# Modulation vectors from unsplit chunks in column tiles, scale first, context later

## What was changed

The shift and scale vectors and three more (gate 1, shift 2, scale 2) are made by TensorE from unsplit C chunks, 40 in all. Their host layout is cut in quarters of 256 columns, so one chunk holds four 128-row blocks of one quarter, and `mod_product` sends the four products, stationary 128 x 32, to four 32-partition parts of one PSUM bank. The parts are summed when the rows are turned into columns (`sel`, `ones`), or spread over the partitions by a product with ones. Only the last gate remains a sum of VectorE, from 8 M chunks in the MLP. The scale's eight chunks are loaded first, then the shift's; the context is loaded after u3, and normed, turned and modulated while u and q are projected. The transposes of x are scaled as they leave PSUM, and the shift is added with the rounding to `hi`. Of the other 24 chunks two stand behind each q tile, and 4, 6 and 6 behind k0, k1 and k2. The inverse counts are still issued ahead of tile k3 (`H[11]` now), and `window` is as it was.

```diff
-    s = [("w_mod_c", j, 1024, "C" if j in WHOLE else "H") for j in range(16)]
-    h = [("w_in_u", j, 1024, "H") for j in range(4)] + [("w_in_q", j, 1024, "H") for j in range(4)]
-    h += [("w_in_k", j, 1024, "H") for j in range(4)] + [("w_in_v", j, 1024, "H") for j in range(4)]
-    m = [("w_mod_r", j, 1024, "M") for j in range(32)]
-    s += h[:11]
+    c = [("w_mod_p", j, 1024, "C") for j in range(40)]
+    u, q, k, v = ([("w_in_" + name, j, 1024, "H") for j in range(4)] for name in "uqkv")
+    s = c[0:12] + u[0:1] + c[12:14] + u[1:2] + c[14:16] + u[2:4]
+    for j in range(4):
+        s += q[j:j + 1] + c[16 + 2 * j:18 + 2 * j]
+    s += k[0:1] + c[24:28] + k[1:2] + c[28:34] + k[2:3] + c[34:40] + k[3:4] + v
+    s += [("w_out", j, 1024, "H") for j in range(8)]
+    m = [("w_mod_r", j, 1024, "M") for j in range(8)]
...
+                if n == CH_AT["w_in_q", 0]:
                     e.dma_start(cx, t["ctx"].rearrange("(i p) d -> p i d", p=P)).then_inc(s_cx, 16)
-                if n == H[N_SPLIT + 11]:
+                if n == H[11]:
                     e.dma_start(big[:, 10432:11456], t["invcnt"].partition_broadcast(P)).then_inc(s_inv, 16)
-                if n == H[N_SPLIT + 13]:
+                if n == H[13]:
...
+            def mod_part(v):
+
+                e.wait_ge(s_whole, 8 * v + 8)
+                if v == 2:
+                    e.wait_ge(s_rowT, 1)
+                if v == 3:
+                    e.wait_ge(s_ss1, 8)
+                if v == 4:
+                    e.wait_ge(s_rowT, 2)
+                e.activation(part[v][:, 0:512], ps[MODB[v]][:, :], ACT.Copy).then_inc(s_rowA, 1)
+
+            def first_turned(p):
+
+                e.wait_ge(s_mod, 2)
+                e.wait_ge(s_xTp, p + 1)
+                for k in (2 * p, 2 * p + 1):
+                    e.activation(xT[:, k, 0:L], ps[4 + p][:, (k % 2) * L:(k % 2 + 1) * L], ACT.Copy,
+                                 scale=A1[:, 2 * k:2 * k + 1]).then_inc(s_xTa, 1)
+
...
             first_norm(0)
             first_norm(1)
-            split(4)
+            mod_part(0)
+            first_turned(0)
+            first_turned(2)
+            split(1)
+            mod_part(1)
+            e.wait_ge(s_mod, 3)
+            e.wait_ge(s_xTa, 4)
+            for k in range(KT):
+                if k == 2:
+                    e.wait_ge(s_xTd, 2)
+                if k == 6:
+                    e.wait_ge(s_xTd, 4)
+                e.activation(Th[:, k, 0:L], xT[:, k, 0:L], ACT.Identity,
+                             bias=modc[:, 2 * k:2 * k + 1]).then_inc(s_Th1, 1)
+            split(3)
...
+                if g == 2:
+                    ctx_turned(0)
+                    ctx_turned(1)
+                if g == 3:
+                    ctx_turned(2)
+                    ctx_turned(3)
+                split(h + RING)
             for a in range(4):
                 h = CH["w_in_q", a]
-                split_by(2, h + AHEAD)
-                modulated(1, 4 + a)
                 e.wait_ge(s_used, h + 1)
-                e.activation(qT[:, a, :], ps[a][:, 0:L], ACT.Copy, scale=0.125).then_inc(s_q, 1)
+                e.activation(qT[:, a, :], ps[ROT[a]][:, 0:L], ACT.Copy, scale=0.125).then_inc(s_q, 1)
+            mod_part(2)
+            split(CH["w_in_k", 1])
...
             first_sum(0)
             first_sum(1)
-            split(2)
             first_scaled(0)
+            first_scaled(1)
+            mod_part(0)
+            e.wait_ge(s_rowT, 1)
+            e.wait_ge(s_sc1b, 1)
+            e.tensor_tensor(pairs(A1), pairs(ps[0][:, 0:16]), twice(sc1b), ALU.add).then_inc(s_mod, 1)
+            e.wait_ge(s_mod, 1)
+            e.tensor_tensor(pairs(A1), pairs(A1), twice(col("g_mix")), ALU.mult).then_inc(s_mod, 1)
+            first_turned(1)
+            first_turned(3)
...
 
             for a in range(4):
-                split(CH["w_in_k", a] + AHEAD)
                 window(a)
+                if a == 2:
+                    mod_part(3)
+                    mod_part(4)
+                split(CH["w_in_k", a] + 2)
+            e.wait_ge(s_rowT, 4)
+            for v, dst, b in ((3, sh2, "b_sh2"), (4, sc2, "b_sc2")):
+                e.tensor_tensor(dst, ps[4][:, 8 * (v - 3):8 * (v - 2)], col(b), ALU.add).then_inc(s_mcol, 1)
+            e.wait_ge(s_mcol, 2)
+            e.scalar_tensor_tensor(out=A2, in0=sc2, scalar=1.0, in1=col("g_mlp"), op0=ALU.add,
+                                   op1=ALU.mult).then_inc(s_A2, 1)
             for j in range(4):
                 split(CH["w_in_v", j] + AHEAD)
 
...
-                if 2 <= n < 10 and sum_at[0] < 24:
-                    sum_mod()
...
+            def mod_product(n):
+
+                v, quarter, kh = n // 8, n % 8 // 2, n % 2
+                at, bank, c0 = C[n], MODB[v] + quarter // 2, quarter % 2 * L
+                e.wait_ge(s_raw[at % RAW], lands(at))
+                if n % 8 == 0 and v == 2:
+                    e.wait_ge(s_mod, 2)
+                if n % 8 == 0 and v == 3:
+                    e.wait_ge(s_mod, 3)
+                    e.wait_ge(s_xTa, 12)
+                if n % 8 == 0 and v == 4:
+                    e.wait_ge(s_rowA, 3)
+                    e.wait_ge(s_rowD, 3)
+                for j in range(4):
+                    k = 4 * kh + j
+                    w = sil[:, k, 0:32] if v < 2 else sil[:, k, 1:33]
+                    m = e.matmul(ps[bank][32 * j:32 * j + 32, c0:c0 + L], w, raw[at % RAW][:, j * L:(j + 1) * L],
+                                 start=(kh == 0), stop=(kh == 1))
+                m.then_inc(s_whole, 1)
+
+            def mod_turned(v, bank, c0, rhs):
+
+                w = rhs.shape[1]
+                e.wait_ge(s_rowA, v + 1)
+                e.wait_ge(s_rowD, v + 1)
+                for j in range(KT):
+                    m = e.matmul(ps[bank][:, c0 + w * j:c0 + w * (j + 1)], part[v][:, j * P:(j + 1) * P], rhs, start=True,
+                                 stop=True)
+                m.then_inc(s_rowT, 1)
...
+                mod_product(n)
+                if 4 <= n < 8:
+                    turn_rows(0, n - 4, n)
+                if n == 9:
+                    mod_turned(0, 0, 0, col("sel"))
+            mod_turned(1, 2, 0, col("sel"))
...
+                if g == 2:
+                    e.wait_ge(s_mod, 3)
+                    turn_rows(1, 0, 2)
+                    turn_rows(1, 1, 3)
             for a in range(4):
-                wstat(CH["w_in_q", a], a, 0, L)
+                e.wait_ge(s_u, a + 1)
+                wstat(CH["w_in_q", a], ROT[a], 0, L)
+                if a == 0:
+                    turn_rows(1, 2, 2)
+                    turn_rows(1, 3, 3)
+                for n in range(16 + 2 * a, 18 + 2 * a):
+                    mod_product(n)
             e.wait_ge(s_T1, 16)
             for a in range(4):
-                e.wait_ge(s_u, a + 1)
+                e.wait_ge(s_q, a + 1)
                 wstat(CH["w_in_k", a], ROT[a], 0, 512)
-            e.wait_ge(s_q, 4)
+                for n in range((24, 28, 34, 40)[a], (28, 34, 40, 40)[a]):
+                    mod_product(n)
+            e.wait_ge(s_const, 1)
+            e.wait_ge(s_k, 1)
+            mod_turned(3, 4, 0, ones[:, 0:1])
+            mod_turned(4, 4, 8, ones[:, 0:1])
...
-                if n in (16, 17):
-                    mod_row_sum(n - 15)
-                if n == 18:
-                    mod_col(1)
-                    mod_col(2)
...
+def _quarters(w):
+
+    return np.ascontiguousarray(w.reshape(2, 4, P, 4, L).transpose(3, 0, 2, 1, 4).reshape(8, P, 1024))
```

More of the change, by code:

```diff
@@ L28 @@
 _at = 0
-for _name, _n in [("ident", 128), ("cc", 16), ("b_sh1", 8), ("b_sc1", 8), ("b_sh2", 8), ("b_sc2", 8),
+for _name, _n in [("ident", 128), ("cc", 16), ("sel", 2), ("b_sh1", 8), ("b_sc1", 8), ("b_sh2", 8), ("b_sc2", 8),
                   ("g_mix", 8), ("g_mlp", 8), ("pool_scale", 4), ("g_ffn1", 8), ("g_mix2", 8), ("g_ffn2", 8),
@@ L80, in stream_plan @@
             s.append(("w_mlp_in_rows", f, 1024, "H") if f < 4 else ("w_mlp_in", f - 4, 1024, "H"))
-        if n >= 16 and n % 2 == 0 and mi < 32:
+        if n >= 16 and n % 2 == 0 and mi < 8:
             s.append(m[mi])
@@ L160, in build @@
         inv = big[:, 10432:11456].rearrange("p (g w) -> p g w", g=4)
-        acc = [big[:, 0:1024], big[:, 1024:2048], big[:, 10432:11456], big[:, 0:1024]]
+        acc = big[:, 1024:2048]
+        flat = [PT[i][:, :, :].rearrange("p a b -> p (a b)") for i in range(2)]
+        part = [flat[0], acc, flat[0], flat[1], acc]
         srcs = [x[:, 0, :], x[:, 1, :], cx[:, 0, :], cx[:, 1, :]]
@@ L187, in build @@
         mask = col("mask").rearrange("p (t w) -> p t w", t=2)
-        half, idle, silu_c = stat(8), stat(1), stat(16)
+        half, idle = stat(8), stat(1)
         ss1, v1, r1 = stat(8), stat(4), stat(4)
@@ L209, in build @@
         CH = {plan[n][0:2]: h for h, n in enumerate(H)}
+        CH_AT = {c[0:2]: n for n, c in enumerate(plan)}
         def lands(n):
@@ L219, in build @@
```

(129 more changed lines are left out.)

135 lines of the change are left out of this document (22 added, 113 removed).

## The computation

```python
mod_x = (jax.nn.silu(c) @ w_mod[l] + b_mod[l])[:, None, :]
mod_c = jax.nn.silu(c_ctx) @ w_mod[l] + b_mod[l]
sh1, sc1, gt1, sh2, sc2, gt2 = jnp.split(mod_x, N_MOD, axis=-1)
csh1, csc1, cgt1, csh2, csc2, cgt2 = jnp.split(mod_c, N_MOD, axis=-1)
h_x = _modulate(x, g_pre_mix[l], sh1, sc1)      # rmsnorm(x) * g * (1 + sc) + sh
h_c = _modulate(ctx, g_pre_mix[l], csh1, csc1)
u_x, q_x, k_x, v_x = _project(h_x, w_in[l])
u_c, q_c, k_c, v_c = _project(h_c, w_in[l])
attn_x = _neighbourhood_attention(q_x, k_x, v_x, k_c, v_c, rpb[l])
mix_x = jnp.concatenate([_pool_mixer(u_x, ...), attn_x], axis=-1) @ w_out[l]
x = x + gt1 * _rmsnorm(mix_x, g_post_mix[l])
y_x = _sq_relu_mlp(_modulate(x, g_pre_mlp[l], sh2, sc2), w_mlp_in[l], w_mlp_out[l])
x = x + gt2 * _rmsnorm(y_x, g_post_mlp[l])
```

## The kernel as it stood

| | us |
|---|---|
| median of 3 runs (lowest, highest) | 940.94 (940.90, 941.39) |
| the profiled execution's own time | 939.73 |
| its span, first to last instruction | 937.9 |
| TensorE busy (matmul) in the span | 876.2 |
| VectorE, ScalarE busy | 570.7, 456.8 |
| VectorE's sums of M chunks, line 834, 28 of them | 35.8 |

### Profiler output for the unedited kernel

How to read it: one execution, slowest core, us unless ns; L and a number is a source line. 1 busy time by engine, 2 the same in 40 slices (tenths; PEclk the granted TensorE clock), 3 DMA queues, 4 the chain that set the end, 5 groups by cost and what they waited for, 6 DMA issues and landing times.

```text
span 937.9 us, 13501 instructions
## 1 busy us (share of the span) xinstructions
PE 876.2 (93%) x5100; PEld 731.8 (78%) x5100; DVE 570.7 (61%) x945; ACT 456.8 (49%) x793; POOL 44.0 (5%) x54
## 2 busy tenths in 40 slices
PE   5899989988999999889999999898888899999996
PEld 1398845557999998779999999786566699999995
DVE  5689677456776656566555555678446565555554
ACT  6572344355655454454444443666445554444442
POOL 1000000000000000000000000046100000000000
PEclk9999989979999999999999999999779999999998
DMA  9769916014788665437566556574012356556621
GB/s 356 272 233 359 402 70 224 23 36 124 253 286 251 194 182 180 119 128 242 185 187 192 184 180 170 170 260 158 1 28 85 89 183 198 183 181 183 198 91 45
DMA packets 45103, 166.11 MB, mean 177 GB/s; under 512 B 4976, under 2 KB 5104, under 8 KB 44784
## 3 DMA queue, kind: packets, MB, share of 16 engines
q1 hardware_dynamic: 45040, 165.26, 53.6%
HBM read 164.19 MB, written 1.05 MB: 176 GB/s over the span
## 4 chain that ended last, share of the span: by engine, by line
PE 85%; DVE 5%; ACT 4%; issue 3%; DMA 2%; POOL 1%; SPq 0%; DVEq 0%; ACTq 0%; POOLq 0%
PE ps L1339 13%; PE ps L1341 13%; PE ps L1340 13%; PE ps L1359 12%; PE ps L1361 12%; PE ps L1363 12%; PE ps L1506 3%; PE ps L1490 1%; PE ps L1520 1%; DVE lo L845 1%; ACT hi L444 1%; ACT PT L456 1%; DMA raw<-in_w_mod_c 1%; PE ps L1719 1%; DMA x<-in_x 1%
## 5 line engine op out<-in xcount | busy, mean ns | idle before, releaser
L845 DVE TENSOR_TENSOR lo<-raw,hi 128x1024 fp32r<-128x1024 f32 (+2 forms) x260 | 315.0, 1219 | 170.9 <-ACT hi L444 170.4
L444 ACT ACTIVATE hi<-raw 128x1024 fp32r<-128x1024 f32 (+2 forms) x260 | 270.2, 1049 | 77.3 <-PE ps L1363 57.9
L1339 PE MATMUL ps<-Th,hi 128*128 128x256 f32 (+1 forms) x960 | 276.4, 288 | 3.8 <-DVE Tl L922 2.3
L1341 PE MATMUL ps<-Th,lo 128*128 128x256 f32 (+1 forms) x960 | 275.7, 287 | 0.0
L1340 PE MATMUL ps<-Tl,hi 128*128 128x256 f32 (+1 forms) x960 | 275.7, 287 | 0.0
L1339 PEld LDWEIGHTS ps<-Th,hi 128*128 128x128 f32 x960 | 184.4, 192 | 9.2 <-issue 3.9
L1359 PE MATMUL ps<-hi,Th 128*128 128x512 f32 (+2 forms) x524 | 181.1, 405 | 7.5 <-DVE lo L845 4.8
L1340 PEld LDWEIGHTS ps<-Tl,hi 128*128 128x128 f32 x960 | 184.6, 192 | 3.7
L1341 PEld LDWEIGHTS ps<-Th,lo 128*128 128x128 f32 x960 | 184.6, 192 | 1.3
L1361 PE MATMUL ps<-lo,Th 128*128 128x512 f32 (+2 forms) x524 | 175.5, 394 | 0.0
L1363 PE MATMUL ps<-hi,Tl 128*128 128x512 f32 (+2 forms) x524 | 174.9, 393 | 0.0
(11 more groups left out here) (173 smaller groups left out, 616.9 us busy)
## 6 DMA issues: line engine op xcount, KB each, us to landing
raw<-in_ffn_down SPq DMA_DIRECT2D x44, 512.0 KB, 3.9
raw<-in_ffn_gate SPq DMA_DIRECT2D x40, 512.0 KB, 3.7
raw<-in_ffn_up SPq DMA_DIRECT2D x40, 512.0 KB, 3.5
raw<-in_w_mod_r SPq DMA_DIRECT2D x32, 512.0 KB, 5.4
raw<-in_w_mlp_out SPq DMA_DIRECT2D x32, 512.0 KB, 4.5
raw<-in_w_mlp_in SPq DMA_DIRECT2D x28, 512.0 KB, 4.4
raw<-in_w_mod_c SPq DMA_DIRECT2D x16, 512.0 KB, 7.7
raw<-in_w_out SPq DMA_DIRECT2D x16, 512.0 KB, 4.5
```

Source lines behind the costliest of these rows:

```text
L444: e.activation(hi[h % RING][:, 0:w], raw[n % RAW][:, 0:w], ACT.Copy).then_inc(s_hi, 1)
L845: e.tensor_tensor(lo[h % RING][:, 0:w], raw[n % RAW][:, 0:w], hi[h % RING][:, 0:w], ALU.subtract).then_inc(s_lo, 1)
L1339: e.matmul(o, a, Th[:, k, c0:c1], start=(k == 0), stop=False)
L1341: return e.matmul(o, b, Th[:, k, c0:c1], start=False, stop=(k == KT - 1))
```

## Forecast, written ahead of the run

TensorE was taken to set the end of the stretch before attention once the projections have begun. Terms -13 - 5 + 10 + 2 + 11 = +5 on 940.94 us gave 946 us, between 934 and 957.

## On the chip

Change in run time: +2.2%.

The kernel after takes 961.23 us (958.95 to 962.21, 4 runs) against 940.92 us before: a ratio of 1.0223, 95% interval 1.0187 to 1.0259. It is 20 us slower. The profiled execution took 960.95 us with a span of 959.1 us, 21.2 us more than the 937.9 us before.

The account below looks back on a forecast made before the run.

Parts of the forecast that it names:

- start, to the end of u3: From the first transfer to u3's end: u3 ends near 46 us where it ended near 59, 13 us won.
- the 24 products between the tiles: Between the q and k tiles: 24 chunk products on TensorE, 0.4 us each in column tiles, cost 10 us.
- turns of context and rows between the tiles: Turns of context and rows on TensorE: cost 2 us.
- pause ahead of k2: Before k2: TensorE idle about 11 us, as VectorE's window(0) waits for the inverse counts before it splits k2.
- attention and what follows v: In attention: two row sums and their turns leave TensorE, 1.81 us twice and about 0.6 twice, 5 us won.
- The shift's last chunk: At the start: the sixteenth chunk lands as about the twentieth 512 KB transfer, 1.28 us each, at 29 us.
- The context's norm: In the u tiles: it holds u3 back, so u3 ends near 46 us.
- the 14 us forecast from the first u product to u3's end: In the u tiles: first u product at 32 us, paced by ScalarE; u3 ends near 46 us.
- The rival named in the prediction: Before k2: counts land early, pause 4 us not 11, products down to 0.25 us, about 935 us; faster 0.30.

## Looking back

### Why the prediction was wrong

The direction was forecast (946 us, slower with a chance of 0.60), but the kernel took 961.23 us, above the range of 934 to 957. The main causes of the loss are two. First, the 24 chunks of gate 1, shift 2 and scale 2 were moved in between the q and k tiles: with them left out (and the inverse counts issued early) the kernel took 931.28 us instead of 949.21, 17.9 us less. Second, there is a pause ahead of k2: with only the inverse counts issued earlier the kernel took 949.21 us instead of 961.23, 12.0 us less (10.9 in the traces at v's end). The change's good part remains: without these two, v ends 1.9 us earlier than before (116.19 against 118.10 us), and the kernel without those three vectors' work took 0.8% less than the kernel before (0.9885 to 0.9951).

That is why the kernel is slower; why it is slower than forecast is another question. The prediction added up five terms to +5 us, and the span grew by 21.2. The terms as the two traces have them, in us:

| term | forecast | measured |
|---|---|---|
| start, to the end of u3 | -13 | -7.9 |
| the 24 products between the tiles | +10 | +11.5 |
| turns of context and rows between the tiles | +2 | +5.1 |
| pause ahead of k2 | +11 | +12.0 |
| TensorE's clock in k2 and v | no term | +5.3 |
| attention and what follows v | -5 | -5.8 |
| left over | | +1.0 |

So the steps that failed in the sum are the start (5.1 us too good), the clock, which had no term (5.3 us), and the turns (3.1 us too cheap): 13.5 of the 16 us by which the sum was off. The price of the 24 products failed as a mechanism: it came near the trace, but what they cost is set by their transfers.

- **The pause ahead of k2, forecast at 11 us: right.** The inverse counts are issued only when the 34th chunk is used; VectorE's window(0) waits for them, and k2's split stands behind it. TensorE idled 12.02 us. Splitting k2 ahead of the window, with the transfer where it was, took 949.32 us, the same as issuing it early (949.21), so the order in VectorE's program is the mechanism.
- **The 24 products, forecast at 10 us between the tiles: the wrong mechanism.** Their time on TensorE was nearly right (11.5 us in the trace), but it is not what sets the cost, which was 17.9 us with the pause out of the way. That the term came near is luck as well: a fp32 product of 512 columns was taken for 0.47 us where it takes 0.94, and the column tiles for a little over twice as fast where they were four times. The sum priced the chunks as TensorE's time and had no term for their transfers but in the pause. With the counts early, all chunks loaded and next to nothing multiplied, the kernel took 947.0 us against 949.2, and k3 started 1.4 us earlier: the transfers of k0, k2 and k3 bound the stretch, and the products ran in time that would else be waits. An unsplit chunk holds its raw buffer until TensorE's product comes in its program, where an H chunk lets it go when it is split, up to five tiles ahead. The trace of the kernel after shows the queue held by it: from 40 to 112 us it waited 38.8 us, in 13 waits of up to 8.8 us, for products of unsplit chunks. From 50 to 60 us it moved 84 GB/s, with the ring full, and then had the chunks and the k tiles to bring at once; without the chunks it was at 289 GB/s from 50 to 60 us, and q1 to k3 followed one another without a pause. k3 also stands seven places behind k2 and goes into its buffer: with the counts early, k3's transfer was issued at 88.11 us, when k2's split ended, and took 9.07 us. No run changed the release of the buffers or the place of the chunks alone, so how the 17.9 us divide between these and the traffic itself stays open.
- **The start, forecast to win 13 us by the end of u3: 7.9 us in fact** (u3 ended at 52.28 us, before at 60.17). The shift's last chunk landed at 30.94 us where 29 was forecast, and 3 us were allowed from there to the first u product. It took 7.1: the turn of the rows alone took 3.5 us, at a granted clock of 0.50. It loads the row parts as stationary 128 x 128, 16 loads that fill 3.48 of its 3.54 us; before, eight transposes with a stationary of 2 x 128 did the same turn in 0.62 us:

```profile
43.83 0.62 PE L1382 MATMUL ps<-cols,big 2*128 2x2 f32 x8 [0.86 <-DVE big L901]
```

u0 ran at the lower clock until 42 us. The context's norm, by which the prediction held u3 back, held nothing back: its transposes ran right behind u2. That the 14 us forecast from the first u product to u3's end were met (14.3) is luck. With seven products of no use ahead of it and behind it the turn took 1.9 us and u0 to u2 9.1 instead of 10.7, but these products delayed the first u product by 1.1 us, and u3 ended only 0.5 us earlier.

- **The turns, forecast at 2 us with those of the context: 5.9.** The context's transposes took 1.7 us (half of it ahead of u3, and so not in the table's 5.1) and the turns of shift 2 and scale 2, ahead of v, 4.2 us, again with 128 x 128 loaded for one column.
- **The clock, for which the sum had no term:** k2 took 8.4 us behind the pause where k1 took 5.7, and v0 to v2 took 19.1 us behind the turns where they took 16.5 before, 5.3 us in all. With the 3.2 us that the turn and u0 to u2 lost to it at the start, that makes some 8.5 of the 16 us (an estimate from these rows and from the run with the extra products; no run kept the clock up in all three places).
- **Attention, forecast to win 5 us: 5.8 us** behind v's end. The row sums, their turns and VectorE's M sums left together; which of them gave what wasn't separated.

In the trace of the kernel after, u3's end to v's end took 92.8 us against 57.9 before, 34.8 more: 5.3 in the q tiles, 22.7 in the k tiles, 4.2 in the turns and 2.6 in v. The products' 11.5 can be read there because the pause hid the transfers: while TensorE stood, the last six chunks landed. The rival named in the prediction, a pause of 4 us with products of 0.25 us, had nothing for it in the trace: the pause was 12.02 us and a product of four tiles 0.47.

### What to carry to other kernels

Whatever an engine waits for in its program holds back everything behind it there: before a transfer is left late in the queue, look what stands behind its first reader, and put the splits that TensorE needs ahead of it. Count the places in the ring as well: two tiles exactly as far apart as the ring is deep share a buffer, and the second's transfer can't start before the first is split. When work is moved from one engine to another, ask who now holds the buffers and for how long; chunks that are freed only by the last engine in the program shorten the run-ahead of the ring, and their transfers then bunch up where the tiles need theirs. To price such a move, leave the work out but keep its transfers, and then leave both out: here the first gave 2 us and the second 18. And give the clock a term of its own in every stretch that stands behind a pause or behind many short products: here k2 took 8.4 instead of 5.7 us behind a pause, and v0 to v2 19.1 instead of 16.5 behind the turns.

### What the runs showed of the hardware

Four column tiles of 128 x 32 on 256 fp32 columns each took the time of one: four chunks in a row took 1.94 us with four tiles each and 1.92 us with one, 0.47 us a chunk. The Trainium skill, "TensorE: Matmul & The Clock Gate", section "Why this matters for your kernels", gives 2.38 times for three such tiles of 512 columns. The runs differ from that figure in the tiling's favour: four tiles in the time of one, so four times the work. I had also misread the price of the fp32 product: the profile records each such product twice. The row of the products in the kernel after counts 320 for 40 chunks of four:

```profile
L1379 PE MATMUL ps<-raw,big 128*32 128x256 f32 x320 | 25.6, 440 | 13.4 <-DMA raw<-in_w_mod_p 13.4
```

So the four records in 1.88 us before, for one unsplit chunk, are two products of 512 columns at 0.94 us each, and by that four of 256 in a row would take 1.88 us and not 0.9 (an estimate; no run made them so). By it the tiling is worth 1.4 us a chunk.

A turn of rows of 1,024 numbers that loads 128 x 128 fp32 as stationary for one or two columns took 1.9 us at 21 us (16 records) and 3.5 us at 33 us, where the clock was granted at 0.50; from 24 to 33 us TensorE had pauses of 0.2 to 1.9 us between its chunks. With seven further products between 27 and 39 us, the first two still at a clock of 0.50, it was 0.92 from 30 to 40 us and the turn took 1.9 us. Ahead of v it fell without any pause: TensorE had worked without one from 97.91 us on, the last 4.2 us on the turns of shift 2 and scale 2, and from 118.8 to 124 us the granted clock was 0.50.
